# FFN-in of an encoder step as a one-level Strassen product

## The chip, the cores and the metric

The kernel runs on one core of one Trainium2 chip. The metric is device microseconds of one execution of the program, as the median of several runs. "TensorE" multiplies, "VectorE" and "ScalarE" work element by element, "SP" is the queue that issues the weight loads, and "POOL" sends some outputs. PSUM is the memory that TensorE adds into; the 8 PSUM banks are used here as four slots of two banks.

## The reference, cut to what matters

Two layers over 640 tokens (512 of a prompt, 8 x 16 of running streams), model width 1024, all in float32. Each layer has four residual stages: an FFN, a convolution and pooling mix, cross attention, a second FFN. The change touches the FFNs, four in all:

```python
def swiglu_ffn(h, w_in, w_out):            # w_in 1024 x 5632, w_out 2816 x 1024
    g, u = jnp.split(h @ w_in, 2, axis=-1)
    return (jax.nn.silu(g) * u) @ w_out
...
x = x + 0.5 * swiglu_ffn(rms_norm(x, ffn_norm[l, 0]), ffn_w_in[l, 0], ffn_w_out[l, 0])
```

## The kernel before

**Arithmetic.** Float32 products are made of three passes. Every operand is split into a high half of a shorter format and the low half that is left, and a product is high x high + high x low + low x high. ScalarE makes a high half (a copy with rounding), VectorE the low half (a subtraction). The step `split(h)` does this for a weight tile of 1024 rows x 128 columns: `split` on ScalarE at L399, on VectorE at L692. The activations are kept transposed, 128 channels on the partitions and 640 tokens along the free axis, as two halves of 320 tokens, since a bank holds 512 columns.

**Items.** The work of TensorE is a written list of items. A `token_item` takes one 128-column weight tile, loops over the 8 chunks of the inner dimension, the three passes and the two token halves, and so issues 48 matmuls of 128 x 128 weights and 320 columns into one PSUM slot; L1149 in `three_passes` is the line of all of them. Items go round the four slots. VectorE empties each slot and counts `item_done`.

**Weights.** SP loads 1 MB (256 columns of the 1024 rows) into one of two `raw` units. `W` holds four split tiles; the split for item h + 4 is written right behind the work on item h on both engines, so the splits run four items ahead. SP reloads a unit when its two tiles are split (`freed`).

**An FFN** goes over its 22 column tiles in three groups of 8, 8 and 6. For two gate and two up tiles (`gate_up`) VectorE multiplies each by the reciprocal root of the mean square, `rstd` (`scaled`, L723), ScalarE applies silu (L478), VectorE multiplies gate by up (L793), and both make the halves of the hidden tile `H`. Then eight items (`update`, L802) multiply the group's hidden tiles by w_out and add half of them to the residual `xT`. While the last group's updates run, ScalarE and VectorE make the next stage's input `X`, the residual times the gains in two halves (L405, L698), and the sum of squares (L411, L707). The mean over channels is two matmuls against a constant (`norm_item`); TensorE does it behind the first item of the stage, and VectorE and ScalarE turn it into `rstd` (L716, L718, L425) while TensorE goes on.

Each engine works its list strictly in order, and waits on semaphore counts. `c.take(name)` is a wait for the next count, `c.own()` a wait for the engine's own last instruction.

## Time and profile before

| | |
|---|---|
| median of 3 runs | 2807.03 us (2804.76 to 2807.26) |
| the profiled execution | 2807.61 us |
| its span, first to last instruction | 2805.5 us |
| TensorE busy, matmuls | 2709.6 us, 18747 instructions |
| VectorE busy | 1296.7 us, 1509 instructions |
| ScalarE busy | 813.8 us, 976 instructions |
| mean granted clock of TensorE | 0.989 of 2.4 GHz |
| loaded from memory | 236.02 MB, 87 GB/s |

Busy time is the time in which an engine has an instruction under way. Matmuls overlap in the pipeline, so the time of a stretch of them divided by their number is what one costs, not the duration of one. In the rows, PEld is TensorE's weight load, DVE is VectorE, ACT is ScalarE, and SPq is the queue of SP; "[1.95 <-ACT W L399]" behind an instruction is the idle time before it and what ended it.

### The profile page before, as it was taken

How to read it: one execution, taken by the hardware profiler on the slowest of the kernel's cores; microseconds unless marked ns; L12 is line 12 of the kernel's file. 1: busy time of each engine (PE TensorE's matmuls, PEld its weight loads, DVE VectorE, ACT ScalarE, POOL GpSimd, SP SyncE). 2: the span in 40 equal slices, each digit the busy share in tenths (PEclk: the TensorE clock that was granted, in tenths of full speed). 3: DMA queues.
4: the chain of work that ended last, by engine and by line, in shares of the span. 5: the costliest groups of instructions: out<-in, count | busy, mean ns of one | idle time of the engine just before them, and what ended most of it. 6: DMA issues, size and time to landing. Idle time of an engine off the chain costs nothing.

```text
span 2805.5 us, 43019 instructions
## 1 busy us (share of the span) xinstructions
PE 2709.6 (97%) x18747; PEld 2661.5 (95%) x18747; DVE 1296.7 (46%) x1509; ACT 813.8 (29%) x976; POOL 57.3 (2%) x115
## 2 busy tenths in 40 slices
PE   7999999999987999999999999999999789999998
PEld 7999999999976999999999999999999589999998
DVE  6333335765553533333553333367555434433335
ACT  4212223213353321222332121232234533212123
POOL 1000000010000000000000000001000000000000
PEclk9999999999999999999999999999999999999999
DMA  4222222222336222222222222222224442222221
GB/s 148 79 76 76 76 72 64 78 63 76 117 128 221 69 80 78 71 78 69 71 83 77 75 76 75 68 83 65 76 76 138 174 139 83 76 76 76 76 68 61
DMA packets 211517, 246.23 MB, mean 88 GB/s; under 512 B 5910, under 2 KB 200178, under 8 KB 211330
## 3 DMA queue, kind: packets, MB, share of 16 engines
q1 hardware_dynamic: 205280, 234.37, 25.4%
q0 software_dynamic: 3728, 5.35, 0.6%
q10 hardware_dynamic: 2322, 3.77, 0.4%
q8 instruction: 148, 2.42, 0.4%
q14 instruction: 39, 0.32, 0.0%
HBM read 236.02 MB, written 7.44 MB: 87 GB/s over the span
## 4 chain that ended last, share of the span: by engine, by line
PE 91%; DVE 5%; DMA 2%; ACT 2%; issue 0%; DVEq 0%; ACTq 0%; SPq 0%
PE psum L1149 88%; PE psum L1178 1%; DMA raw<-in_cache_mem_k 1%; DMA raw<-in_cache_mem_v 1%; DVE W L692 1%; PE psum L1404 1%; DVE Mf L880 0%; PE psum L1173 0%; DVE X L1050 0%; PE psum L1384 0%; ACT Mf L605 0%; ACT Mf L629 0%; DVE Mf L723 0%; DVE Mf L1134 0%; DVE sqsum L707 0%
## 5 line engine op out<-in xcount | busy, mean ns | idle before, releaser
L1149 PE MATMUL psum<-X,W 128*128 128x320 f32 x10752 | 1593.2, 310 | 13.3 <-DVE stage L908 9.7
L1149 PEld LDWEIGHTS psum<-X,W 128*128 128x128 f32 x10752 | 1585.6, 189 | 15.8 <-DVE stage L908 10.2
L1149 PE MATMUL psum<-H,W 128*128 128x320 f32 x5760 | 848.8, 309 | 5.0 <-DVE H L1093 2.8
L1149 PEld LDWEIGHTS psum<-H,W 128*128 128x128 f32 x5760 | 845.5, 188 | 7.2 <-DVE H L1093 3.2
L692 DVE TENSOR_TENSOR W<-raw,W 128x1024 fp32r<-128x1024 f32 x384 | 470.5, 1225 | 310.8 <-ACT W L399 300.6
L399 ACT ACTIVATE W<-raw 128x1024 fp32r<-128x1024 f32 x384 | 407.4, 1061 | 456.9 <-DVE xT L802 369.1
L723 DVE TENSOR_TENSOR Mf<-psum,rstd 128x640 f32<-128x640 f32 x216 | 178.1, 824 | 501.5 <-PE psum L1149 489.8
L431 ACT ACTIVATE H<-Mf 128x640 fp32r<-128x640 f32 x104 | 76.7, 738 | 615.6 <-DVE Mf L793 477.6
L802 DVE SCALAR_TENSOR_TENSOR xT<-psum,xT 128x640 f32<-128x640 f32 x128 | 105.5, 824 | 319.2 <-PE psum L1149 319.2
L478 ACT ACTIVATE Mf<-Mf 128x640 f32<-128x640 f32 x88 | 65.1, 739 | 398.4 <-DVE Mf L723 396.1
L728 DVE TENSOR_TENSOR H<-Mf,H 128x640 fp32r<-128x640 f32 x120 | 99.1, 826 | 101.6 <-ACT H L431 89.2
L405 ACT ACTIVATE X<-xT,parl 128x640 fp32r<-128x640 f32 x72 | 59.8, 831 | 228.6 <-DVE xT L802 227.2
L1149 PE MATMUL psum<-W,X 128*128 128x256 f32 x768 | 95.1, 284 | 4.3 <-DVE X L986 3.2
L1149 PEld LDWEIGHTS psum<-W,X 128*128 128x128 f32 x768 | 93.0, 192 | 5.2 <-DVE Mf L723 3.7
L698 DVE SCALAR_TENSOR_TENSOR X<-xT,parl,X 128x640 fp32r<-128x640 f32 x72 | 63.7, 884 | 62.4 <-ACT X L405 61.7
L793 DVE TENSOR_TENSOR Mf<-Mf 128x640 f32<-128x640 f32 x88 | 72.6, 825 | 9.2
L359 POOL DMA_DIRECT2D out<-stage x64 | 33.0, 523 | 1784.8 <-DVE stage L908 1784.8
L707 DVE TENSOR_TENSOR sqsum<-sqsum,Mf 128x640 f32<-128x640 f32 x63 | 52.0, 825 | 6.6
L411 ACT ACTIVATE Mf<-xT 128x640 f32<-128x640 f32 x63 | 46.7, 741 | 4.9 <-DVE sqsum L707 3.0
L1178 PE MATMUL psum<-ident,Mf 128*128 128x128 f32 (+3 forms) x248 | 36.6, 291 | 11.5 <-DVE Mf L1099 4.9
L1178 PEld LDWEIGHTS psum<-ident,raw 128*128 128x128 f32 x256 | 32.0, 156 | 15.8 <-DMA raw<-in_cache_mem_k 8.7
L1178 PEld LDWEIGHTS psum<-ident,Mf 128*128 128x128 f32 (+3 forms) x248 | 29.8, 145 | 16.6 <-DVE Mf L1099 8.1
(117 smaller groups left out, 691.7 us busy)
## 6 DMA issues: line engine op xcount, KB each, us to landing
raw<-in_ffn_w_in SPq DMA_DIRECT2D x88, 1024.0 KB, 5.1
raw<-in_ffn_w_out SPq DMA_DIRECT2D x32, 1024.0 KB, 5.2
raw<-in_mix_w_in SPq DMA_DIRECT2D x16, 1024.0 KB, 5.5
raw<-in_xattn_wkv SPq DMA_DIRECT2D x16, 1024.0 KB, 5.5
raw<-in_cache_mem_k SPq DMA_DIRECT2D x16, 1024.0 KB, 4.9
raw<-in_cache_mem_v SPq DMA_DIRECT2D x16, 1024.0 KB, 4.9
raw<-in_ffn_w_out SPq DMA_DIRECT2D x16, 768.0 KB, 4.5
raw<-in_mix_w_out SPq DMA_DIRECT2D x8, 1024.0 KB, 5.2
```

The source lines that it names most:

```text
L399: nc.scalar.activation(w_half(0, h), raw_half(h), ACT.Copy).then_inc(S["w_hi"], 1)
L405: nc.scalar.activation(X[:, 0, m, :], xT[:, m, :], ACT.Copy, scale=parl[:, gcol + m:gcol + m + 1])\
L431: nc.scalar.activation(out, v, ACT.Copy).then_inc(S["hid_hi"], 1)
L478: nc.scalar.activation(gate[e], gate[e], ACT.Silu).then_inc(S["gate_silu"], 1)
L692: TT(w_half(1, h), raw_half(h), w_half(0, h).bitcast(f32), ALU.subtract).then_inc(s, 1)
L698: nc.vector.scalar_tensor_tensor(out=X[:, 1, m, :], in0=xT[:, m, :], scalar=parl[:, gcol + m:gcol + m + 1], in1=X[:, 0, m, :].bitcast(f32) ...
L723: TT(two(out), tok(slot_of(n)), two(rstd[:, :]), ALU.mult).then_inc(s, 1)
L728: TT(hidden(1, chunk), v, hidden(0, chunk).bitcast(f32), ALU.subtract).then_inc(s, 1)
L793: TT(val[e], val[e], gate[e], ALU.mult).then_inc(s, 1)
L802: nc.vector.scalar_tensor_tensor(out=x, in0=tok(slot_of(n)), scalar=scale, in1=x, op0=ALU.mult, op1=ALU.add).then_inc(s, 1)
L1149: last = mm(out, lhs(a, o), rhs(b, o), start=(k == 0 and n == 0), stop=(k == K - 1 and n == 2))
L1178: return nc.tensor.transpose(out, in_, ident[0:k, 0:k])
```

## The change

FFN-in is computed as a 2 x 2 block product with seven block multiplications instead of eight. The blocks of the weights are the two halves of the inner dimension (rows 0 to 511 and 512 to 1023) against two neighbouring column tiles; those of the activations are the same inner halves against the two token halves. A **pair** is two gate tiles and the two up tiles that belong to them, which share the activations: each **product** (step 0 to 6) is 4 inner chunks x 3 passes x 2 (gate, up), 24 matmuls of 320 columns, into the two banks of one slot.

The activations' seven operands, the **forms** (B11, B21, N2, N1, T3, B22, T4: quarters of the scaled residual, their differences and sums, each in two halves), are made once for each FFN. 16 of their 22 low-half steps lie in the preceding stage's updates (`forms_of`), the late ones behind these (`late_forms`: T3, B22) and in the first pair (`last_values`, `last_form`: T4). They take the place of `X` there and lie partly over memory that other stages use. The weights' operands are quarters of `raw` and four sums, which VectorE adds behind the splits of steps 0, 1 and 2 of the next pair. SP loads a pair as two inner halves, each in two issues of 512 KB; unit 0 is free after step 3's split, unit 1 after step 6's.

In PSUM the products use three of the slots: A (products 0, 2, 4, 6 add up there), B (1), C (3, 5); A alternates between two slots from pair to pair. ScalarE copies A after product 0 (`middle` into mid1), A after product 2 (mid2) and C after product 3 (mid5), and VectorE adds B, A and C to these copies (`combine`); a product that adds to a slot waits for the copy (`m_copied`), and product 6 waits until VectorE has read A. `rstd` is applied to the gate alone in the first two groups, where the update multiplies the output by it (`scaled_update`), and to gate and up in the third (`both`). The pooling and convolution inputs are loaded (`mix_rows`) during the last group instead of at the layer's start, and the slots and counters are numbered anew. `load`, `three_passes` and the other stages' arithmetic stay.

The core of the diff: the loads, ScalarE's pair, the weight sums, VectorE's forms and pair, TensorE's pair, the update of the first two groups.

```diff
+            def load_rows(l, w, col, u):
+
+                for e in range(2):
+                    sp.dma_start(raw[:, u, e * 1024:(e + 1) * 1024].rearrange("p (k n) -> p k n", n=256),
+                                 ffn_w_in[ds(l, 1), w, u * 512:(u + 1) * 512, ds(col + e * DFF, 256)]
+                                 .rearrange("a (k p) n -> p (a k) n", p=P)).then_inc(S[f"raw_full{u}"], 16)
+                    c.note(f"raw_full{u}", 16)
+
+            def freed(u):
+
+                if used[u]:
+                    sp.wait_ge(S["w_ready"], used[u])
+                    c.settle()
...
-                    for i in range(1 if w == 0 and g == 0 else 0, k // 2):
+                    for i in range(0, k // 2):
                         for u in range(2):
-                            freed()
-                            load(u, w_in(l, w, i * 256 + (g0 * P + u * DFF)))
+                            freed(u)
+                            load_rows(l, w, i * 256 + g0 * P, u)
+                        used[0], used[1] = ring[0] + 4, ring[0] + STEPS
+                        ring[0] += STEPS
...
+            def pair(l, w, i, A, C, h, first):
+
+                c.take("prod_ready")
+                if first:
+                    act.wait_ge(S["sq_added"], 7 * (4 * l + 3 * w + 1))
+                middle(mid1, A, 1)
+                split(h + 4)
+                c.take("prod_ready")
+                if first:
+                    rms()
+                    last_form()
+                split(h + 5)
+                silu(mid1)
+                c.take("prod_ready")
+                middle(mid2, A, 3)
+                split(h + 6)
+                result_hi(mid1, 2 * i, 0)
+                c.take("prod_ready")
+                middle(mid5, C, 2)
+                split(h + 7)
+                c.take("prod_ready")
+                split(h + 8)
+                silu(mid5, -1.0)
+                c.take("prod_ready")
+                split(h + 9)
+                result_hi(mid5, 2 * i + 1, 1)
+                silu(mid2)
+                c.take("prod_ready")
+                split(h + 10)
+                result_hi(mid2, 2 * i, 1)
+                silu(last_res)
+                result_hi(last_res, 2 * i + 1, 0)
+                c.note("hid_ready", 4)
+
+            def update(m, h, gcol=None, more=True, forms=False):
 
                 c.take("item_ready")
...
                 c.take("w_hi")
                 s = step("w_ready")
                 TT(w_half(1, h), raw_half(h), w_half(0, h).bitcast(f32), ALU.subtract).then_inc(s, 1)
+                strassen, at = weights_at(h)[0:2]
+                if strassen and at < 3:
+                    for out, a, b in (((blocks(wsum), quarter(0, 1), quarter(0, 0)),),
+                                      ((quarter(0, 1), quarter(0, 1), quarter(1, 1)),
+                                       (quarter(0, 0), quarter(0, 0), quarter(0, 1))),
+                                      ((quarter(1, 0), quarter(1, 0), quarter(0, 0)),))[at]:
+                        s = step("sum_made")
+                        TT(out, a, b, ALU.add).then_inc(s, 1)
...
+            def forms_of(m, gcol):
+
+                k = m % 4
+                if m < 4:
+                    s = step("diff_made")
+                    TT(diff[m % 2], xT[:, m, 0:HT], xT[:, m, HT:T], ALU.subtract).then_inc(s, 1)
+                    form_lo(F_B11, k, xT[:, m, 0:HT], gain(gcol, m))
+                    form_lo(F_N1, k, diff[m % 2], gain(gcol, m))
+                else:
+                    c.take("b12_made")
+                    s = step()
+                    nc.vector.scalar_tensor_tensor(out=value(F_T3, k), in0=xT[:, m, HT:T], scalar=gain(gcol, m),
+                                                   in1=value(F_T3, k), op0=ALU.mult, op1=ALU.subtract).then_inc(s, 1)
+                    s = step("q_made")
+                    nc.vector.scalar_tensor_tensor(out=value(F_T4, k), in0=xT[:, k, 0:HT], scalar=gain(gcol, k),
+                                                   in1=value(F_T3, k), op0=ALU.mult, op1=ALU.add).then_inc(s, 1)
+                    form_lo(F_B21, k, xT[:, m, 0:HT], gain(gcol, m))
+                    form_lo(F_N2, k, value(F_T4, k), -1.0)
+
+            def late_forms(gcol):
+
+                c.take("xn_hi")
+                s = step("xn_ready")
+                TT(form(F_T3)[:, 1, :, :], value(F_T3, 0, 4).rearrange("p (k t) -> p k t", k=4),
+                   form(F_T3)[:, 0, :, :].bitcast(f32), ALU.subtract).then_inc(s, 1)
+                for k in range(4):
+                    form_lo(F_B22, k, xT[:, 4 + k, HT:T], gain(gcol, 4 + k))
...
+            def combine(buf, s_, prod, mid):
+
+                dve.wait_ge(S["prod_ready"], prod)
+                dve.wait_ge(S["m_copied"], mid)
+                s = step("psum_read")
+                TT(two(buf), tok(s_), two(buf), ALU.add).then_inc(s, 1)
...
+            def pair(w, i, A, B, C, h, first, both):
+
+                n = pairs_done[0]
+                pairs_done[0] += 1
+                split(h + 4)
+                if first:
+                    last_values(G_FFN[w])
+                combine(mid1, B, STEPS * n + 2, 3 * n + 1)
+                if first:
+                    first_item(I_FFN[w], 1)
+                    last_form()
+                normed(mid1, 0, both)
+                split(h + 5)
+                gated_up(mid1, mid1[:, HT:T], 1.0)
+                split(h + 6)
+                result_lo(mid1, 2 * i, 0)
+                split(h + 7)
+                combine(mid5, A, STEPS * n + 5, 3 * n + 3)
+                normed(mid5, 1, both)
+                split(h + 8)
+                gated_up(mid5, mid5[:, HT:T], -1.0)
+                combine(mid2, C, STEPS * n + 6, 3 * n + 2)
+                normed(mid2, 1, both)
+                split(h + 9)
+                result_lo(mid5, 2 * i + 1, 1)
+                gated_up(mid2, mid2[:, HT:T], 1.0)
+                dve.wait_ge(S["prod_ready"], STEPS * n + 7)
+                s = step("gate_f32")
+                if both:
+                    nc.vector.scalar_tensor_tensor(out=two(last_res), in0=tok(A), scalar=-1.0,
+                                                   in1=rstd[:, 0:HT].unsqueeze(1).broadcast_to([P, 2, HT]),
+                                                   op0=ALU.mult, op1=ALU.mult).then_inc(s, 1)
+                else:
+                    nc.vector.scalar_tensor_tensor(out=last_res[:, 0:HT], in0=bank(A, 0, 0, HT), scalar=-1.0,
+                                                   in1=rstd[:, 0:HT], op0=ALU.mult, op1=ALU.mult).then_inc(s, 1)
+                split(h + 10)
+                result_lo(mid2, 2 * i, 1)
+                if both:
+                    gated_up(last_res, last_res[:, HT:T], 1.0)
+                else:
+                    gated_up(last_res, bank(A, 1, 0, HT), -1.0)
+                result_lo(last_res, 2 * i + 1, 0)
+
...
+            def product(s, h, out, start, ready=None):
+
+                c.take("w_ready")
+                for k in range(4):
+                    if ready:
+                        pe.wait_ge(S["xn_ready"], ready(k))
+                    for n, (a, b) in enumerate(((0, 0), (0, 1), (1, 0))):
+                        for e in range(2):
+                            last = mm(bank(out, e, 0, HT), w_half(a, h)[:, e * 4 + k, :], form(FORMS[s])[:, b, k, :],
+                                      start=(start and k == 0 and n == 0), stop=(k == 3 and n == 2),
+                                      skip_group_check=not start)
+                last.then_inc(S["prod_ready"], 1)
+
+            def pair(w, i, A, B, C, h, first):
+
+                n, v = pairs_done[0], c.value("xn_ready")
+                pairs_done[0] += 1
+                ready = (lambda k: v + 2 * k + 1, lambda k: v + 9 + 2 * k, lambda k: v + 10 + 2 * k,
+                         lambda k: v + 2 * k + 2, lambda k: v + 17, lambda k: v + 18 + k,
+                         lambda k: v + N_FORM) if first else (None,) * STEPS
+                if i < 2:
+                    c.take("item_done")
+                else:
+                    pe.wait_ge(S["hid_ready"], c.value("hid_ready") - 4)
+                product(0, h, A, True, ready[0])
+                if i == 0:
+                    c.take("item_done")
+                else:
+                    pe.wait_ge(S["psum_read"], 3 * n - 2)
+                product(1, h + 1, B, True, ready[1])
+                if first:
+                    norm_item(I_FFN[w])
+                pe.wait_ge(S["m_copied"], 3 * n + 1)
+                product(2, h + 2, A, False, ready[2])
+                if i == 0:
+                    c.take("item_done")
+                else:
+                    pe.wait_ge(S["psum_read"], 3 * n)
+                product(3, h + 3, C, True, ready[3])
+                pe.wait_ge(S["m_copied"], 3 * n + 2)
+                product(4, h + 4, A, False, ready[4])
+                pe.wait_ge(S["m_copied"], 3 * n + 3)
+                product(5, h + 5, C, False, ready[5])
+                pe.wait_ge(S["psum_read"], 3 * n + 2)
+                product(6, h + 6, A, False, ready[6])
+                c.note("hid_ready", 4)
+                if first:
+                    c.note("xn_ready", N_FORM)
...
+            def scaled_update(m, n, h):
+
+                c.take("item_ready")
+                scaled(last_res, n)
+                s = step()
+                nc.vector.scalar_tensor_tensor(out=xT[:, m, :], in0=last_res, scalar=0.5, in1=xT[:, m, :],
+                                               op0=ALU.mult, op1=ALU.add).then_inc(s, 1)
+                split(h + 4)
```

## Rows read from the trace of the kernel before

**Rows 1.** the page's line of engines: busy us, share of the span, instructions.
```profile
PE 2709.6 (97%) x18747; PEld 2661.5 (95%) x18747; DVE 1296.7 (46%) x1509; ACT 813.8 (29%) x976; POOL 57.3 (2%) x115
```

**Rows 2.** the chain that ended last: start us, us, what, matmuls in it.
```profile
38.49 458.17 PE psum L1149 x3120
...
952.74 464.64 PE psum L1149 x3168
```

**Rows 3.** VectorE's groups by shape: busy us, mean ns of one, idle before.
```profile
L692 DVE TENSOR_TENSOR W<-raw,W 128x1024 fp32r<-128x1024 f32 x384 | 470.5, 1225 | 310.8 <-ACT W L399 300.6 <-DVE H L728 0.5
...
L723 DVE TENSOR_TENSOR Mf<-psum,rstd 128x640 f32<-128x640 f32 x216 | 178.1, 824 | 501.5 <-PE psum L1149 489.8 <-ACT rstd L425 9.5
...
L698 DVE SCALAR_TENSOR_TENSOR X<-xT,parl,X 128x640 fp32r<-128x640 f32 x72 | 63.7, 884 | 62.4 <-ACT X L405 61.7
...
L870 DVE TENSOR_TENSOR Mf<-psum,rstd 128x320 f32<-128x320 f32 x8 | 3.9, 491 | 0.3
```

**Rows 4.** ScalarE's groups by shape, same columns.
```profile
L399 ACT ACTIVATE W<-raw 128x1024 fp32r<-128x1024 f32 x384 | 407.4, 1061 | 456.9 <-DVE xT L802 369.1 <-PE psum L1149 64.4 <-PE psum L1178 4.7
...
L478 ACT ACTIVATE Mf<-Mf 128x640 f32<-128x640 f32 x88 | 65.1, 739 | 398.4 <-DVE Mf L723 396.1 <-PE psum L1149 2.3
...
L581 ACT ACTIVATE X<-psum 128x512 fp32r<-128x512 f32 x16 | 9.6, 599 | 1.0
...
L581 ACT ACTIVATE X<-psum 128x1024 fp32r<-128x1024 f32 x8 | 8.2, 1027 | 0.7
...
L563 ACT ACTIVATE X<-memT,parl 128x256 fp32r<-128x256 f32 x16 | 8.1, 509 | 8.7 <-PE psum L1149 8.2
```

**Rows 5.** timeline inside layer 0's second FFN: start us, us, instruction.
```profile
967.37 1.23 DVE L692 TENSOR_TENSOR W<-raw,W 128x1024 fp32r<-128x1024 f32 x1 [1.95 <-ACT W L399]
...
968.69 0.37 SPq L255 DMA_DIRECT2D raw<-in_ffn_w_in  x1
...
968.70 0.82 DVE L723 TENSOR_TENSOR Mf<-psum,rstd 128x640 f32<-128x640 f32 x1
...
969.63 0.82 DVE L793 TENSOR_TENSOR Mf<-Mf 128x640 f32<-128x640 f32 x1
...
970.54 0.74 ACT L431 ACTIVATE H<-Mf 128x640 fp32r<-128x640 f32 x1 [3.20 <-DVE Mf L793]
...
971.31 0.83 DVE L728 TENSOR_TENSOR H<-Mf,H 128x640 fp32r<-128x640 f32 x1 [0.86 <-ACT H L431]
```

**Rows 6.** the page's DMA issues: KB each, us to landing.
```profile
raw<-in_ffn_w_in SPq DMA_DIRECT2D x88, 1024.0 KB, 5.1
```

**Rows 7.** timeline after that FFN's norm statistics, VectorE and ScalarE.
```profile
953.64 4.15 DVE L718 RECIPROCAL sqsum<-sqsum 128x640 f32<-128x640 f32 x1
...
957.95 1.28 ACT L425 ACT_TABLE_LOAD   x1 [9.68 <-DVE sqsum L718]
...
959.24 0.74 ACT L425 ACTIVATE rstd<-sqsum 128x640 f32<-128x640 f32 x1
...
960.01 0.82 DVE L723 TENSOR_TENSOR Mf<-psum,rstd 128x640 f32<-128x640 f32 x1 [2.22 <-ACT rstd L425]
```

**Rows 8.** timeline of the prologue: the first instruction on the normalized input.
```profile
16.71 1.69 ACT L405 ACTIVATE X<-xT,parl 128x640 fp32r<-128x640 f32 x2 [1.15 <-DVEq L753]
```

**Rows 9.** TensorE's timeline around two idle times; granted clock behind each.
```profile
562.94 9.88 PE L1149 MATMUL psum<-X,W 128*128 128x320 f32 x48 [4.86 <-DVE stage L908]
...
849.00 1.07 PE L1404 MATMUL psum<-raw,Mf 128*32 128x256 f32 x16 [2.34 <-DMA raw<-in_cache_mem_v]
...
563.00:567.00 4.00, 4.00 (x15) 4.00 (x16) 3.72 (x8) 0.00 (x0) 3.54 (x7) 0.50 0.08 19
...
849.00:850.00 1.00, 1.00 (x16) 0.41 (x16) 0.00 (x0) 0.00 (x0) 0.00 (x0) 1.00 1.00 414
```

**Rows 10.** TensorE's groups by shape: weights repeated, weights changed each time.
```profile
L1149 PE MATMUL psum<-W,X 128*128 128x256 f32 x768 | 95.1, 284 | 4.3 <-DVE X L986 3.2 <-DVE W L692 1.1
...
L1149 PE MATMUL psum<-X,H 128*128 128x256 f32 x192 | 24.3, 284 | 0.0
```

More of the change, by code:

```diff
@@ L60 @@
 N_LAYER = 2 * N_FFN + N_MIX + N_ATT
[L62 removed]
+SKIPS = (FFN_OUT[2], I_ATT + A_WO, I_FFN[1] + FFN_OUT[2])
 N_PRO = 8
@@ L327, in _ @@
                 ffn_loads(l, 1)
-                for u in range(2 if l + 1 < DEPTH else 0):
-                    freed()
-                    load(u, w_in(l + 1, 0, u * DFF))
         @block.gpsimd
@@ L394, in split @@
             def split(h):
-                if h % 2 == 0:
-                    c.take(f"raw_full{(h // 2) % 2}", 16)
+                strassen, u, half, opens = weights_at(h)
+                if strassen and u < 2:
+                    c.take(f"raw_full{u}", 32)
+                elif strassen and u in (2, 5):
+                    c.take("sum_made", 3 if u == 2 else 1)
+                elif opens:
+                    c.take(f"raw_full{u}", 16)
                 c.own()
@@ L468, in _ @@
             split(3)
-            def gate_up(q, h0, first):
-                for e in range(2):
-                    c.take("item_ready")
-                    if first and e == 0:
-                        rms()
-                    c.take("item_done")
-                    c.own()
-                    nc.scalar.activation(gate[e], gate[e], ACT.Silu).then_inc(S["gate_silu"], 1)
-                    c.did("gate_silu")
-                    split(h0 + 4 + e)
-                for e in range(2):
-                    c.take("item_ready")
-                    c.note("item_done")
-                    hidden_hi(hidden(0, q(e)), val[e])
-                    split(h0 + 6 + e)
@@ L487, in update, with middle, silu @@
-            def update(m, h, gcol=None, more=True):
+            def middle(out, s, seen):
+                before = c.value("hid_ready")
+                if before:
+                    act.wait_ge(S["hid_ready"], before - 4 + seen)
+                c.own()
+                nc.scalar.activation(two(out), tok(s), ACT.Copy).then_inc(S["m_copied"], 1)
+                c.did("m_copied")
+            def silu(buf, sign=1.0):
+                c.take("gate_f32")
+                c.own()
+                nc.scalar.activation(buf[:, 0:HT], buf[:, 0:HT], ACT.Silu, scale=sign).then_inc(S["gate_silu"], 1)
+                c.did("gate_silu")
@@ L771, in _, with first_item @@
             c.n["item_ready"] = N_PRO
[L773 to L775 removed]
+            def first_item(n, taken=2):
+                c.take("item_ready", taken)
                 rms(n)
                 c.take("rstd_ready")
[L779 to L795 removed]
@@ new lines, in ffn @@
+            def ffn(l, w, last=False):
+                h = l * H_LAYER + (H_FFN0, H_FFN1)[w]
+                A, B, C = in_slots(w)
+                late_forms(G_FFN[w])
+                for g, k in enumerate(GROUPS):
+                    for i in range(0, k // 2):
+                        pair(w, i, A[i % 2], B, C, h, g == 0 and i == 0, g == 2)
+                        h += STEPS
+                    n = I_FFN[w] + FFN_OUT[g]
+                    for m in range(KC):
+                        if g < 2:
+                            scaled_update(m, n + m, h + m)
+                        elif last:
+                            update(m, n + m, h + m, 0.5, None, False)
+                            add_square(m)
+                            if m < 4:
+                                split(h + m + 4)
+                        else:
+                            update(m, n + m, h + m, 0.5, (G_MIX, G_NEXT)[w], True, w == 1)
@@ new lines, in ffn @@
+            def ffn(l, w):
+                h = l * H_LAYER + (H_FFN0, H_FFN1)[w]
+                A, B, C = in_slots(w)
+                c.take("item_done")
+                for g, k in enumerate(GROUPS):
+                    hid = c.value("hid_ready")
+                    for i in range(0, k // 2):
+                        pair(w, i, A[i % 2], B, C, h, g == 0 and i == 0)
+                        h += STEPS
+                    if g < 2:
+                        pe.wait_ge(S["hid_ready"], c.value("hid_ready") - 4)
+                    else:
+                        pe.wait_ge(S["psum_read"], 3 * pairs_done[0] - 2)
```

378 lines of the change are left out of this document (236 added, 142 removed).

## The prediction

> **What bounds the kernel now.** I read the engines' busy times first: TensorE is busy for 97% of the span, VectorE for less than half of it [rows 1]. A share says nothing of a stage, so the chain that ended last comes next. It crosses each of the four FFNs in one TensorE piece, with no other engine between its first and last matmul: 3120 matmuls in 458.17 us, 3168 in 464.64 us [rows 2]. That is 0.1467 us a matmul, and the FFNs hold nothing but matmuls on their path. What is taken from TensorE there is gained, as long as VectorE and ScalarE stay behind the matmuls. So the question of this change is how near they come, and the rows to read next are the durations of one instruction of each kind on these two [rows 3, 4], and what passes between the end of one and the start of the next that waits for it [rows 5]: 0.10 us from VectorE to itself, 0.03 from ScalarE to VectorE (and to itself), 0.09 from VectorE to ScalarE or to SP's queue.
>
> **What it removes.** Four column tiles cost 4 x 48 = 192 matmuls today and 7 x 24 = 168 after. There are 11 such pairs in an FFN, 44 in all: 1056 matmuls, at 0.1467 us each **154.9 us**. A product is 24 matmuls, 3.52 us, and a pair 24.64 us.
>
> **What it adds to VectorE, per pair.** Seven splits and four weight sums of 1024 columns, 1.225 us each as the split is; three combines of 640 columns from PSUM, 0.824; twelve of 320 columns (three norms, four gate-times-up, four low halves, one last norm), 0.491 [rows 3]. With 0.10 us between them: 11 x 1.325 + 3 x 0.924 + 12 x 0.591 = 24.4 us. Today the same four tiles take four splits, four normings, two gate products and two low halves, 12.7 us. So VectorE alone fits under the 24.64 us of TensorE by 0.2 us, and any wait in its order is a wait of the pair.
>
> **The waits in its order.** VectorE and ScalarE take turns, each strictly in its listed order. I follow the loop from the end of one `middle(mid1)` to the next. A 320-column ScalarE step is 0.739 less 320 x 0.84 ns, 0.47 us; a middle (640 columns from PSUM) lies between the rows for 512 and 1024, 0.71 us [rows 4].
> (1) ScalarE's `split(h+4)` 1.09, then VectorE's half of it, the combine and the norm of mid1: 0.03 + 1.225 + 0.10 + 0.824 + 0.10 + 0.491 = 2.77. Together 3.86.
> (2) ScalarE must do silu, `middle(mid2)` and `split(h+6)` before VectorE can do the latter: 0.09 + 0.50 + 0.74 + 1.06, then 0.03 + 1.225. Together 3.65.
> (3) That split frees raw unit 1, whose reload the next pair's step 1 needs: SP 0.09, the load 5.1 us [rows 6], ScalarE's `split(h+8)` 0.03 + 1.06, hand-over 0.03. Together 6.31. I take two half-loads to land like one whole one; the queue spends 0.37 us on one issue [rows 5].
> (4) VectorE from `split(h+8)` to the last gate-times-up: three splits and three sums, 1.225 each, one combine 0.824, seven of 0.491, and thirteen gaps: 12.9.
> (5) ScalarE's last `result_hi` and the next `middle(mid1)`: 0.09 + 0.50 + 0.71 = 1.30.
> The sum is **28.0 us**, and TensorE cannot start product 2 of the next pair before its end, since this product adds to the bank that the copy reads. It needs only 24.64. So TensorE waits 3.4 us in every pair once the loop binds. Bounds from both sides: 0 when the waits are hidden (VectorE's 24.4 us fit), and 3.4 us plus what the clock adds (below); I take 3.4, since each link of the loop is a wait written in the order and each duration has a row.
>
> **Group by group.** Before each FFN-out VectorE has time (3.2 us of work in an item of 48 x 0.1467 = 7.04 us), so a group begins unlagged and its last pair has no sums behind it.
> Second group, four pairs: in the first pair VectorE is tied to TensorE up to `split(h+7)`, which starts 8.9 us after the end of product 1; then 4.2 us to `split(h+8)`, 12.9 and 1.3: 27.3 against 24.6, a wait of 2.7. Two more of 3.4: **9.5 us**.
> Third group, three pairs with up normed too: three norms of 640 columns instead of 320 lie in the loop (0.333 us each): 3.7 + 4.4, and some 1.2 where the FFN-out of six chunks comes to the last two of them before they are made: **9.2 us**.
> First group. The norm statistics now stand after product 1, and ScalarE makes the late forms before it copies mid1. VectorE comes to the last output item 1.9 us late, since the items with sums and forms cost it 7.2 to 8.5 us. It updates 2.1 us after product 0 began; ScalarE's forms, square and split for that item end at 6.7, the late forms (1280 columns, 1.28, and four of 320 with a gain, 0.59 each) at 10.3, mid1 at 11.1, where product 2 could have begun at 8.1: 3.0 us. Then VectorE ends `split(h+4)` at 13.4, four `last_values` (a gain for each channel makes 640 columns 884 ns and 320 so 551 [rows 3]) and the combine at 16.9, and only now takes the statistics: add 0.9, reciprocal 4.15, table load and square root 2.2 [rows 7], T4's high half 1.28 and low half 1.5, norm 0.6; ScalarE's silu and `middle(mid2)` end at 29.2, and product 4 waits for them from 18.2 on: 11 us. Today the same reciprocal and root stand behind three 7 us items. Part (3) to (5) from the end of `split(h+6)` at 31.5 then give 52.0 for mid1 of the second pair, against 46.9: 5.1 us. With two more of 3.4 the group costs **26 us** where it follows the attention output (twice).
> For layer 1's first FFN these items are 36 matmuls, 5.28 us, and VectorE needs 5.9 us in items 1 to 3 and 7.2 to 8.6 in 4 to 6: it is 9 us late instead of 1.9, **33 us**.
> For layer 0's first FFN all forms lie in the prologue. They begin at 16.7 [rows 8], and VectorE has 18 us of forms, four splits and four sums 10.6, two copies 2.7, seven square sums 6.5 and small copies 1.2: with a wait or two it is 56.6 on the clock. ScalarE's late forms (3.6) and mid1 follow, and product 2 starts near 61.1, where today the matmuls after the statistics start at 38.5 [rows 2]: 22.6 late in place of 3.0, **46 us**.
>
> **What costs nothing.** The second operation of `scaled_update` (0.92 us, 64 times) fits in the 7.04 us items; without that cover it is 59 us. The moved `mix_rows` loads have seven items of 5.28 us to land. ScalarE's work per pair (seven splits, three middles, eight steps of 320 columns) is 13.9 us: it matters only by its place in the loop. The extra semaphore waits I count at nothing: their hand-overs are in the gaps.
>
> **The sum.** Stalls: 26 + 26 + 33 + 46 in first groups, 4 x 9.5, 4 x 9.2: 206 us. The profiled execution took 2807.61 us around its span of 2805.5, 2.1 us that stay; the median of the runs is 0.6 us lower, which is left in. 2807.6 - 154.9 + 206 = 2858.7, rounded to **2860 us**, 1.9% slower.
>
> **The rivals.**
> *TensorE stays the bound (faster).* VectorE's 24.4 us fit into 24.64, and if the load of unit 1 and ScalarE's turns hide, only the starts cost: 14.1 us each for four first pairs, 7 and 20 more for layer 1 and the prologue, 83 us, giving 2736. With these starts and what else I count, the pair decides at about 26.4 us: there the 32 pairs that follow another in their group lose 1.6 us less each, 51 us in all, and nothing is gained or lost. The Trainium skill's "Perfetto Trace Analysis" (Identifying the Most-Contended Engine) would have one judge TensorE by the busy share of its weight loads. By that rule the 95% in this trace [rows 1] says TensorE, and the sum would be 2807.6 - 154.9 = 2652.7 with nothing given back. Against it stand the rows: no wait of today's trace says what happens when VectorE's cover of 12 us per four tiles shrinks to 0.2.
> *The clock falls at the stalls (slower still).* After 4.86 us of idleness 48 matmuls took 9.88 us instead of 7.2 (48 at 0.1467, and the last one's end), at a granted clock of 0.50 (the lower level, 1.2 GHz); after 2.34 us the clock stayed at 1.00, the upper level of 2.4 GHz [rows 9]. A repeated wait of 3.4 us lies between. If it halves the clock, products 2 and 3 take 2.7 us more, and the loop over them (product 2, product 3, `middle(mid5)`, `split(h+7)`, then VectorE to the end) becomes 30 us instead of 27.3: 2 us over the loop above, 32 times, 64 us: 2922. The Trainium skill warns of this pattern in "TensorE: Matmul & The Clock Gate" (HAM oscillation): pauses that come in every tile make the array run its next matmuls cold each time. No FFN in this trace pauses, so only the mixing stage's one row bears on it.
> *The products run slower.* Each matmul now changes its weights. The score items do so already: 24.3 us for 192 matmuls of 256 columns, against 95.1 for 768 where weights repeat [rows 10], 126.6 and 123.8 ns. At 2.8 ns on 7392 matmuls this is 21 us if TensorE were the bound, 2674; in my loop it hides in the waits.
>
> **Chances and range.** My loop 0.56, with its own range 2815 to 2895 (a link of 0.5 us is 16 us); the clock 0.16, to 2930; TensorE stays the bound, wholly or nearly (the slower products within it), 0.22, mostly 2670 to 2795; between them, no change, 0.06. Two runs of this kernel differ by 0.1%, so 0.2% either way is taken as no difference. For 8 in 10 the range is 2770 to 2915. Slower 0.72, same 0.06, faster 0.22.
>
> **What would show it.** Pairs 28 us apart inside a group, and TensorE's idle time put down to `middle` copies at product 2; VectorE busy for some 78% of these stretches (24.4 us less 26 gaps, of 28), with waits for ScalarE at the splits of h+4, h+6, h+7 and h+8; a gap of some 11 us in each first pair before product 4; matmuls of the FFN-in at 7392. I am wrong if pairs come every 25 us (the waits hide), if unit 1's load lands before VectorE asks, or if granted clocks of 0.5 fill the pairs.

## The result, and the profile after

The changed kernel took 2908.5 us (median of 4 runs, 2904.3 to 2910.09) against 2807.15 us of the kernel before beside it: a ratio of 1.0361, 95% interval 1.0343 to 1.0379. It is slower by 3.6%, where 1.9% was forecast. That lies inside the range of 2770 to 2915, with 6.5 us to spare, but above the 2815 to 2895 of the loop alone. Its profiled span is 2906.7 us, 101.2 us longer than before.

The page's line of engines [rows 1], and the chain's shares by engine and by line:

```profile
PE 2631.5 (91%) x17691; PEld 2570.2 (88%) x17691; DVE 1875.9 (65%) x2301; ACT 1114.3 (38%) x1480; POOL 57.4 (2%) x115
...
PE 56%; DVE 25%; ACT 9%; DMA 6%; issue 2%; DVEq 0%; SPq 0%; ACTq 0%
```

TensorE has 1056 matmuls less and is busy 78 us less, not 155. VectorE, absent from the FFN stretches of the chain before [rows 2], is now a quarter of the chain. The groups of instructions say where the time stands (columns as in [rows 3]):

```profile
L1541 PE MATMUL psum<-XF,W 128*128 128x320 f32 x7392 | 1163.6, 321 | 185.7 <-ACT F L596 157.8 <-DVE memT L996 11.8 <-DVE W L858 9.6
...
L858 DVE TENSOR_TENSOR W<-raw,W 128x1024 fp32r<-128x1024 f32 x472 | 578.5, 1226 | 230.4 <-ACT W L481 206.6 <-DVE F L1026 0.5 <-DVE F L1024 0.5
...
L1017 DVE TENSOR_TENSOR F<-psum,F 128x640 f32<-128x640 f32 x132 | 108.9, 825 | 25.4 <-PE psum L1541 10.5 <-DVE W L858 0.5 <-DVE F L1032 0.5
...
L596 ACT ACTIVATE F<-psum 128x640 f32<-128x640 f32 x132 | 93.2, 706 | 107.3 <-PE psum L1541 101.7
```

The 7392 matmuls of FFN-in (L1541) stood idle for 185.7 us, 157.8 of them for `middle` (L596). And they were busy for 1163.6 us, where 7392 x 0.1467 is 1084.4: 79 us more. So -154.9 + 185.7 + 79.2 = +110, of 101 measured; the kernel before had some 10 us of such waits at its own start (3.61 and 6.12 us, where its first matmuls wait for weights and for the statistics). VectorE's split, its combine and ScalarE's copy last as long as forecast (1.225, 0.824, 0.71).

TensorE's timeline over layer 0's two FFN starts, and at 237.39 the start of a second group: start us, us, what, matmuls, and the wait before them.

```profile
61.70 10.04 PE L1541 MATMUL psum<-XF,W 128*128 128x320 f32 x48 [9.65 <-ACT F L596]
78.54 19.17 PE L1541 MATMUL psum<-XF,W 128*128 128x320 f32 x120 [6.80 <-ACT F L596]
101.36 26.43 PE L1541 MATMUL psum<-XF,W 128*128 128x320 f32 x168 [3.66 <-ACT F L596]
131.51 26.44 PE L1541 MATMUL psum<-XF,W 128*128 128x320 f32 x168 [3.72 <-ACT F L596]
160.58 20.65 PE L1541 MATMUL psum<-XF,W 128*128 128x320 f32 x120 [2.62 <-ACT F L596]
...
237.39 31.84 PE L1541 MATMUL psum<-XF,W 128*128 128x320 f32 x216
...
979.37 7.20 PE L1541 MATMUL psum<-XF,W 128*128 128x320 f32 x48
...
990.14 7.30 PE L1541 MATMUL psum<-XF,W 128*128 128x320 f32 x48 [2.50 <-ACT F L596]
1008.59 19.98 PE L1541 MATMUL psum<-XF,W 128*128 128x320 f32 x120 [11.15 <-ACT F L596]
1031.41 24.91 PE L1541 MATMUL psum<-XF,W 128*128 128x320 f32 x168 [2.84 <-ACT F L596]
1059.64 26.43 PE L1541 MATMUL psum<-XF,W 128*128 128x320 f32 x168 [3.32 <-ACT F L596]
1089.55 20.41 PE L1541 MATMUL psum<-XF,W 128*128 128x320 f32 x120 [3.48 <-ACT F L596]
```

Every pair that follows another in its group stops at product 2, for 2.5 to 3.9 us; the first pair of a second or third group does not (237.39). The whole trace has 20 stretches of 168 matmuls between two such stops: four take 24.9 us, thirteen some 26.4 and three 27.4 to 27.7. The windows view tells what sets the two apart: from:to and length, the engines' busy time, then TensorE's granted clock, the DMA share and GB/s.

```profile
101.36:131.51 30.15, 26.43 (x168) 26.17 (x168) 21.87 (x26) 13.33 (x19) 0.00 (x0) 0.94 0.23 70
131.51:160.58 29.07, 26.44 (x169) 26.18 (x169) 21.86 (x26) 13.35 (x19) 0.00 (x0) 0.93 0.24 75
...
131.60:134.00 2.40, 2.40 (x13) 2.40 (x14) 1.28 (x2) 2.02 (x2) 0.00 (x0) 0.72 0.86 290
134.00:137.00 3.00, 3.00 (x16) 3.00 (x16) 2.76 (x4) 0.60 (x2) 0.00 (x0) 0.65 0.00 0
137.00:140.00 3.00, 3.00 (x22) 3.00 (x22) 1.45 (x2) 2.11 (x3) 0.00 (x0) 1.00 0.00 0
...
1031.50:1034.00 2.50, 2.50 (x17) 2.50 (x18) 1.38 (x2) 2.02 (x2) 0.00 (x0) 1.00 0.83 288
```

After the wait that ends at 131.51 the clock falls from the upper level towards the lower (means of 0.72 and 0.65 over 2.4 and 3 us) and is back at 137; after the one that ends at 1031.41 it stays up. VectorE is busy 21.9 us in a pair, 73 and 75% of it.

The loop of one pair, on the engines' timeline, from the end of `middle(mid1)` (130.76 + 0.70) to the next:

```profile
132.59 1.23 DVE L858 TENSOR_TENSOR W<-F,W 128x1024 fp32r<-128x1024 f32 x1 [1.42 <-ACT W L481]
...
134.81 0.49 DVE L1026 TENSOR_TENSOR F<-F,rstd 128x320 f32<-128x320 f32 x1
...
136.87 0.71 ACT L596 ACTIVATE F<-psum 128x640 f32<-128x640 f32 x1 [1.06 <-PE psum L1541]
137.61 1.06 ACT L481 ACTIVATE W<-raw 128x1024 fp32r<-128x1024 f32 x1
138.71 1.23 DVE L858 TENSOR_TENSOR W<-raw,W 128x1024 fp32r<-128x1024 f32 x1 [1.48 <-ACT W L481]
...
140.02 0.92 SPq L336 DMA_DIRECT2D raw<-in_ffn_w_in  x2
...
145.39 1.06 ACT L481 ACTIVATE W<-raw 128x1024 fp32r<-128x1024 f32 x1 [3.13 <-DMA raw<-in_ffn_w_in]
...
146.48 1.23 DVE L858 TENSOR_TENSOR W<-raw,W 128x1024 fp32r<-128x1024 f32 x1 [0.23 <-ACT W L481]
...
158.71 0.49 DVE L1032 SCALAR_TENSOR_TENSOR F<-psum,F 128x320 f32<-128x320 f32 x1
159.24 0.47 ACT L551 ACTIVATE H<-F 128x320 fp32r<-128x320 f32 x1 [2.05 <-DVE F L1032]
...
159.82 0.70 ACT L596 ACTIVATE F<-psum 128x640 f32<-128x640 f32 x1
```

The five legs measure 3.84 (to 135.30), 4.64 (to 139.94), 6.54 (to 146.48), 12.72 (to 159.20) and 1.32 us, 29.06 together, where 3.86, 3.65, 6.31, 12.9 and 1.30 were forecast. The one that is off is the second: ScalarE came to `middle(mid2)` and waited 1.06 us for product 2, which ran at the lower clock.

### The profile page after: what moved, and what is told of

Read it like the earlier page. It is cut to its first block, busy times and chain, and to the rows that moved or that the text cites. A ratio compares the mean times of both kernels' runs of the same rounds, so it can differ in the third digit from the quotient of the medians.

```text
span 2906.7 us, 43256 instructions
## 1 busy us (share of the span) xinstructions
PE 2631.5 (91%) x17691; PEld 2570.2 (88%) x17691; DVE 1875.9 (65%) x2301; ACT 1114.3 (38%) x1480; POOL 57.4 (2%) x115
## 3 DMA queue, kind: packets, MB, share of 16 engines
q1 hardware_dynamic: 206688, 234.38, 24.9%
## 4 chain that ended last, share of the span: by engine, by line
PE 56%; DVE 25%; ACT 9%; DMA 6%; issue 2%; DVEq 0%; SPq 0%; ACTq 0%
PE psum L1450 39%; PE psum L1541 14%; DVE W L858 8%; DVE raw L866 5%; DMA raw<-in_ffn_w_in 4%; ACT W L481 3%; DVE F L1032 2%; ACT F L596 2%; DVE F L1017 2%; PE psum L1486 1%; DVE H L1039 1%; ACT XF L499 1%; DMA raw<-in_cache_mem_k 1%; ACT H L551 1%; DMA raw<-in_cache_mem_v 1%
## 5 line engine op out<-in xcount | busy, mean ns | idle before, releaser
L1541 PE MATMUL psum<-XF,W 128*128 128x320 f32 x7392 | 1163.6, 321 | 185.7 <-ACT F L596 157.8
L1541 PEld LDWEIGHTS psum<-XF,W 128*128 128x128 f32 x7392 | 1150.5, 198 | 198.5 <-ACT F L596 169.6
L481 ACT ACTIVATE W<-raw 128x1024 fp32r<-128x1024 f32 x472 | 501.3, 1062 | 739.5 <-DVE F L956 366.2
L858 DVE TENSOR_TENSOR W<-raw,W 128x1024 fp32r<-128x1024 f32 x472 | 578.5, 1226 | 230.4 <-ACT W L481 206.6
L1450 PE MATMUL psum<-XF,W 128*128 128x320 f32 x2304 | 347.6, 312 | 10.0 <-DVE F L1208 10.0
L1450 PEld LDWEIGHTS psum<-XF,W 128*128 128x128 f32 x2304 | 342.9, 190 | 11.4 <-DVE F L1208 10.5
L551 ACT ACTIVATE H<-F 128x320 fp32r<-128x320 f32 (+1 forms) x192 | 95.1, 495 | 301.3 <-DVE F L1032 153.8
L866 DVE TENSOR_TENSOR raw<-raw 128x1024 f32<-128x1024 f32 x132 | 161.7, 1225 | 4.5
L596 ACT ACTIVATE F<-psum 128x640 f32<-128x640 f32 x132 | 93.2, 706 | 107.3 <-PE psum L1541 101.7
L1017 DVE TENSOR_TENSOR F<-psum,F 128x640 f32<-128x640 f32 x132 | 108.9, 825 | 25.4 <-PE psum L1541 10.5
L1450 PE MATMUL psum<-W,XF 128*128 128x256 f32 x768 | 95.1, 284 | 4.0 <-DVE XF L1286 3.2
L1450 PEld LDWEIGHTS psum<-W,XF 128*128 128x128 f32 x768 | 93.0, 192 | 4.8 <-DVE F L956 3.7
```

The costliest lines, as they stand in the source:

```text
L481: nc.scalar.activation(w_half(0, h), raw_half(h), ACT.Copy).then_inc(S["w_hi"], 1)
L551: nc.scalar.activation(out, v, ACT.Copy).then_inc(S["hid_hi"], 1)
L596: nc.scalar.activation(two(out), tok(s), ACT.Copy).then_inc(S["m_copied"], 1)
L858: TT(w_half(1, h), raw_half(h), w_half(0, h).bitcast(f32), ALU.subtract).then_inc(s, 1)
L866: TT(out, a, b, ALU.add).then_inc(s, 1)
L1017: TT(two(buf), tok(s_), two(buf), ALU.add).then_inc(s, 1)
```

## The experiments

In all of them "the changed kernel" is the one above, at 2908.5 us. "Product matmuls" are the 7392 of FFN-in. In brackets behind a time stand its ratio to the kernel before and the 95% interval of that.

**Two weight sums, one at a time.** Both cost VectorE 1.225 us in each pair; only their places differ. The first lies in the time in which the loop waits for unit 1's load, the last in leg 4.

```diff
-                    for out, a, b in (((blocks(wsum), quarter(0, 1), quarter(0, 0)),),
+                    for out, a, b in ((),
...
-                                      ((quarter(1, 0), quarter(1, 0), quarter(0, 0)),))[at]:
+                                      ())[at]:
```

Without the first sum:

> The first of the four weight sums of a pair is left out, and step 4 takes an unsummed quarter of unit 1 in its place, so 1.33 us of VectorE's work per pair goes, at a point that lies beside the reload of unit 1. The changed kernel takes 2908.5 us. Theory (the loop of turns between ScalarE and VectorE through the reload sets the pair): VectorE only comes earlier to a split that waits for the reload anyway, 0 to 0.3 us per pair, so 2898 to 2908. Rival (the amount of VectorE's work sets the pair): 1.33 us in each of the 32 pairs that follow another, 43 us, so about 2866, and the same as leaving out another sum.

Without the last sum:

> The last of the four weight sums of a pair (behind step 2's split) is left out, and step 5 takes the unsummed quarter, so again 1.33 us of VectorE's work goes, now at a point behind the reload, in the loop. Theory (the loop): 1.33 us less in each of 32 pairs, 43 us, and since TensorE's wait falls from some 3.2 to 1.9 us its clock may stay up and give another 1 us per pair: 2830 to 2866, well below the kernel without the first sum. Rival (the amount of VectorE's work): the same time as without the first sum, about 2866.

Measured 2899.34 us (1.0327, 1.0312 to 1.0342) without the first, 2835.58 (1.01, 1.0084 to 1.0117) without the last: 9 and 73 us off, for the same 44 instructions. So it was the place in the loop that decided, not VectorE's total. The 73 us is more than 32 x 1.325 = 42: busy time of the product matmuls fell too, from 1163.6 to 1131.6 us.

**A shorter load.** Unit 1 gets 640 of its 1024 KB.

```diff
+                    if short[0] and (u, e) == (1, 1):
+                        sp.dma_start(raw[:, 1, 1024:1280], ffn_w_in[ds(l, 1), w, 512:640, ds(col + DFF, 256)]
+                                     .rearrange("a p n -> p (a n)")).then_inc(S["raw_full1"], 16)
```

> From the second pair on, unit 1 gets only 640 of its 1024 KB: the up half's rows but the first 128 are left out, and old weights stay there. The load lands some 2 us earlier. Theory (loop): VectorE waited only 0.2 to 0.95 us for this reload's split in the two pairs read, so 0.2 to 1 us in 32 pairs, 2876 to 2902. Rival (the reload is what binds the pair): 1.8 us in each, 58 us, about 2850.

Measured 2877.46 us (1.0249, 1.0234 to 1.0265), 31 less, at the theory's lower end: the load is a link, not the whole of the wait.

**Filling the wait.** Before product 2 TensorE issues 18 matmuls on operands that are ready, into a bank that product 3 starts anew. It leaves nothing out.

```diff
+                if i > 0:
+                    pe.wait_ge(S["w_ready"], c.value("w_ready") + 1)
+                    pe.wait_ge(S["psum_read"], 3 * n)
+                    for _ in range(18):
+                        mm(bank(C, 0, 0, HT), w_half(0, h + 2)[:, 0, :], form(FORMS[2])[:, 0, 0, :], start=True, stop=True)
                 pe.wait_ge(S["m_copied"], 3 * n + 1)
                 product(2,
```

> Before product 2 of each pair that follows another, TensorE does 18 matmuls more into a slot that is free there and overwritten behind (2.6 us, in the time in which it would wait); nothing else changes. Theory (the clock falls at the wait and product 2 then takes 5.2 instead of 3.5 us, which costs the loop some 1 us): granted clock from 0.953 to 0.98 or more, 20 to 32 pairs shorter by 1 to 1.6 us, 2860 to 2890. Rival (the slow clock hides in the loop's other waits): no change, 2905 to 2912. Were TensorE the bound, 32 x 2.6 = 84 us more, 2992.

Measured 2872.48 us (1.0234, 1.0218 to 1.0249), 36 less, with more work. TensorE's timeline and a window behind a filled wait, to be read against 131.51 above:

```profile
125.95 2.80 PE L1569 MATMUL psum<-XF,W 128*128 128x320 f32 x18
129.90 24.90 PE L1541 MATMUL psum<-XF,W 128*128 128x320 f32 x168 [1.15 <-ACT F L596]
...
130.00:133.00 3.00, 3.00 (x21) 3.00 (x22) 1.90 (x2) 2.00 (x2) 0.00 (x0) 1.00 0.68 231
```

The pair starts anew after 28.69 us (101.21 to 129.90), at a clock of 1.00, where it took 30.15. So the fall of the clock lengthens the loop itself by about 1 us a pair (36/32). The granted clock of the whole run rose from 0.953 to 0.971 only, not to the 0.98 that I expected: behind some filled waits the matmuls were still slow (168 in 26.30 us from 296.71 on, after 2.46 us of waiting).

**ScalarE's order.** The next pair's `middle(mid1)` and first split go ahead of the last silu and `result_hi`, so that product 2 no longer waits for VectorE's last three steps.

```diff
                 result_hi(mid2, 2 * i, 1)
+                if after is not None:
+                    opening(after, h + STEPS, 4)
                 silu(last_res)
                 result_hi(last_res, 2 * i + 1, 0)
```

> ScalarE's list is changed in one place: the next pair's copy of mid1 and its split stand before the last silu and the last high half of this pair, not behind them; all work stays. Theory (TensorE waits at product 2 because this copy stands at the end of the loop): the wait at product 2 goes in the second pair of a group, what is left is VectorE's own pace of some 27 us a pair, and TensorE meets it later and less, so 2800 to 2840. Rival (VectorE's pace sets the pair, and the place of the copy only names the wait): the wait moves to product 4 or 6, 2890 to 2908.

Measured 2824.7 us (1.0062, 1.0047 to 1.0077): 84 of the 101 us are gone, with every instruction still there. Idle before the product matmuls fell from 185.7 to 125.8 us, their busy time from 1163.6 to 1135.2.

**The statistics first.** In the first pair VectorE takes the norm statistics before `split(h+4)`, and the forms B22 and T4 come later.

```diff
+                if first:
+                    c.take("item_ready")
+                    rms(I_FFN[w])
                 split(h + 4)
-                if first:
-                    last_values(G_FFN[w])
                 combine(mid1, B, STEPS * n + 2, 3 * n + 1)
-                if first:
-                    first_item(I_FFN[w], 1)
-                    last_form()
...
+                if first:
+                    b22_forms(G_FFN[w])
                 split(h + 5)
+                if first:
+                    last_values(G_FFN[w])
...
                 split(h + 6)
+                if first:
+                    last_form()
```

> In the first pair of each FFN VectorE takes the norm statistics (add, reciprocal) before its split and the late B22 halves, and both engines make T4 after mid2's copy and not before; all work stays. Theory (product 4 waits 11 us for a silu that stands behind the statistics and T4): product 4 waits some 2 us, 8 to 9 us less in each of the four first pairs, 2868 to 2880. Rival (the first pair's work on VectorE is what counts, its order is not): the second pair waits longer instead, 2895 to 2908.

Measured 2888.45 us (1.0289, 1.0273 to 1.0304): 20 less, under the 28 to 40 that I expected. TensorE's timeline in layer 0's second FFN:

```profile
996.27 3.78 PE L1551 MATMUL psum<-XF,W 128*128 128x320 f32 x24 [0.63 <-ACT F L596]
1003.58 5.31 PE L1551 MATMUL psum<-XF,W 128*128 128x320 f32 x24 [3.52 <-ACT F L596]
...
1024.05 27.07 PE L1551 MATMUL psum<-XF,W 128*128 128x320 f32 x168 [4.03 <-ACT F L596]
```

The 11.15 us became 0.63 + 3.52, but the second pair's wait grew from 2.84 to 4.03, in part as the rival had it, and the 168 matmuls behind it take 27.07 us for 24.91. Over the whole run the idle time before the product matmuls fell by 20 us (185.7 to 165.7) and their busy time stayed (1163.6 to 1163.0).

**Both moves.**

> Both reorderings together; all work stays. Theory: the gains add up, since the one concerns the pairs that follow another and the other the first pairs, 2765 to 2810, about the kernel before (2807) or a little under it. Rival (VectorE's work per pair): 2880 to 2905.

Measured 2806.16 us (0.9993, 0.9984 to 1.0003): as before the change. The gains add up: 84 and 20 us alone, 102 together.

**Sums on POOL.** The first and the last sum move to the idle engine.

```diff
+                        nc.gpsimd.tensor_tensor(blocks(wsum), quarter(0, 1), quarter(0, 0), ALU.add)\
+                            .then_inc(S["pool_made"], 1)
...
+                        nc.gpsimd.tensor_tensor(quarter(1, 0), quarter(1, 0), quarter(0, 0), ALU.add)\
+                            .then_inc(S["pool_made"], 1)
```

> The first and the last of the four weight sums of each pair go from VectorE to POOL; all work stays, in the order of the changed kernel. Theory: like the kernels without the one and the other sum (2899 and 2836 against 2908), together 2825 to 2850, if POOL's sum of 1024 columns takes no more than some 5 us (its scaling of 1024 columns took 2.8 us in the prologue of before). Rival (POOL and VectorE take the same data's path in turns, or POOL is late): VectorE's instructions beside POOL's get longer, or the splits of steps 4 and 5 wait for POOL, 2880 and more.

Measured 2955.08 us (1.0524, 1.0508 to 1.054): 47 slower than the changed kernel. The timeline of one pair's two sums, and a VectorE group:

```profile
148.99 2.41 POOL L451 TENSOR_TENSOR F<-raw 128x1024 f32<-128x1024 f32 x1 [21.33 <-DVE W L881]
149.31 0.82 DVE L1039 TENSOR_TENSOR F<-psum,F 128x640 f32<-128x640 f32 x1 [0.41 <-PE psum L1563]
150.17 1.57 DVE L1048 TENSOR_TENSOR F<-F,rstd 128x320 f32<-128x320 f32 x1
...
155.97 2.41 POOL L455 TENSOR_TENSOR raw<-raw 128x1024 f32<-128x1024 f32 x1 [4.57 <-DVE raw L888]
...
155.99 2.73 DVE L1054 SCALAR_TENSOR_TENSOR F<-F 128x320 f32<-128x320 f32 x1
...
L1054 DVE SCALAR_TENSOR_TENSOR F<-F 128x320 f32<-128x320 f32 x144 | 142.6, 990 | 15.0
```

POOL takes 2.41 us for what VectorE does in 1.225, and a VectorE step of 0.49 us that starts beside it ends only 0.34 us after POOL: 2.73. The step at 150.17 likewise takes 1.57 for 0.49. The combine at 149.31, which reads one operand from PSUM, ran beside POOL's sum and kept its 0.82. Over the whole run VectorE is busy for 1882.8 us, 7 more than in the changed kernel, though 88 sums (108 us) were taken from it: the steps beside POOL lost all that the sums had saved, and some of these steps lie in the loop.

**The two links that are left.** On top of both moves: unit 1 is loaded by column tile, the first tile as soon as step 5's split is made (early); ScalarE makes the splits of steps 6 and 0 before the copies mid2 and mid5 (swap); both (full).

```diff
+                        for t in range(2):
+                            if i:
+                                used[1] = ring[0] - 1 + t
+                            freed(1)
+                            load_rows(l, w, i * 256 + g0 * P, 1, t)
...
+                split(h + 6)
                 middle(mid2, A, 3)
-                split(h + 6)
...
+                split(h + 7)
                 middle(mid5, C, 2)
-                split(h + 7)
```

Early:

> The version with ScalarE's order and the statistics moved (2806.2 us), plus: unit 1 is loaded by column tile, its first tile as soon as step 5's split is made, its second after step 6's. In that version's trace VectorE's pair of 27.5 us holds 3.9 us of waits, 1.6 of them at the split of step 1, put down to the load. Theory (the load is one of the links in series of the loop): the 1.6 us go, 32 times, 51 us: 2735 to 2775. Rival (VectorE's 24.4 us and ScalarE's turns set the pair, the load is late only because nothing asks for it sooner): within 15 us of 2806. Second rival (rows of 512 bytes instead of 1024 land later): not under 2800.

Swap:

> The version with ScalarE's order and the statistics moved (2806.2 us), plus: ScalarE makes the splits of steps 6 and 0 before its copies mid2 and mid5 instead of behind them. VectorE's waits there are 0.53 and 0.71 us in that version's trace. Theory (unit 1's reload hangs on the split of step 6 and stays the last link): only the 0.53 us in front of the reload goes, 32 times, 17 us: 2780 to 2800, and VectorE's wait at the split of step 1 grows by the other 0.7. Rival (VectorE's time sets the pair): 1.24 us 32 times, 40 us: 2755 to 2775.

Full:

> Both edits together. Theory (after them VectorE has only 1.0 us of waits left in a pair: 27.5 - 1.6 - 1.24 = 24.7, TensorE's own 24.64): 2.8 us 32 times, 91 us, from 2806: 2700 to 2740, 3% below the kernel before, with the granted clock at 0.98 or more. Rival (another link comes up behind these, or a short wait still lowers the clock): 2741 to 2790, with waits over 1 us at product 2.

Measured: early 2783.33 us (0.9907, 0.989 to 0.9924), swap 2795.16 (0.9952, 0.9937 to 0.9966), full 2761.58 (0.9832, 0.9817 to 0.9846), which beats the kernel before by 1.7%. TensorE's timeline of full, first group:

```profile
101.89 24.90 PE L1569 MATMUL psum<-XF,W 128*128 128x320 f32 x168 [1.10 <-ACT F L605]
127.23 24.90 PE L1569 MATMUL psum<-XF,W 128*128 128x320 f32 x168 [0.44 <-ACT F L605]
152.57 10.82 PE L1569 MATMUL psum<-XF,W 128*128 128x320 f32 x72 [0.44 <-ACT F L605]
```

Here pairs come every 25.34 us, 0.7 over TensorE's own 24.64, and the matmuls run at full speed (24.90). Swap's time came out as its theory had it, though the wait at the split of step 1 grew by 0.14 us only (1.60 to 1.74) and not by 0.7. Early took off 23 us and full 45, where 51 and 91 were expected: I had read VectorE's waits from one pair of the first group and multiplied them by 32. With both moves made, the second pair of a group waits 1.0 us at most (TensorE's timeline of that kernel, a second group, where the second pair does not stop at all):

```profile
224.13 56.60 PE L1558 MATMUL psum<-XF,W 128*128 128x320 f32 x384
282.62 25.28 PE L1558 MATMUL psum<-XF,W 128*128 128x320 f32 x168 [1.89 <-ACT F L596]
309.69 18.17 PE L1558 MATMUL psum<-XF,W 128*128 128x320 f32 x120 [1.79 <-ACT F L596]
```

Twelve of the 32 pairs are such second pairs. That leaves 20, and the pair of the first group came down from 27.50 to 26.09 us with early and to 25.34 with full: 20 x 1.41 and 20 x 2.16 are 28 and 43 us, an estimate near the 23 and 45 measured.

For full the size fell into the rival's range, and so did a part of what it named: in the third groups product 2 still waits over 1 us.

```profile
416.72 24.91 PE L1569 MATMUL psum<-XF,W 128*128 128x320 f32 x168 [1.38 <-ACT F L605]
443.06 10.83 PE L1569 MATMUL psum<-XF,W 128*128 128x320 f32 x72 [1.43 <-ACT F L605]
```

In the first groups the theory's short waits came from the third pair on (0.4 to 0.8 us); the second waits 1.0 to 1.5.

## Why the prediction was right, point by point

**What bounds it.** Right: VectorE and ScalarE, in turns with the load, took TensorE's place as the bound. The rival by which TensorE stays the bound (2736, or 2652.7 by the busy share of the weight loads) fell at once: that share is 88% after, still the highest but for the matmuls themselves, while the pair is set elsewhere. The rival of slower products fell too: with no stop between them 216 product matmuls take 31.84 us (237.39), 0.147 each as before, so weights that change at each matmul cost nothing here.

**The loop.** Right in its order and in four of five legs to within 0.25 us. That the pair is a chain of waits and not a sum of VectorE's work is shown from four sides: equal work taken out at two places (9 and 73 us), a shorter load (31), a changed order with no work less (84), and, with that order and the statistics moved, an earlier load and two swaps (45).

**The load of unit 1.** Forecast 5.1 us as one whole; it landed 5.4 us after the split that freed it (140.02 to 145.39). A small miss.

**The first groups.** From product 0 to the end of the second pair's `middle(mid1)` I had 52.0 us behind the attention output; it took 52.04 (979.37 to 1031.41); so close a match is luck, since product 2 waited 2.50 us for 3.0 forecast. The gap before product 4 is 11.15 us for 11. In the prologue product 2 was to start near 61.1 and did at 61.70. The rest of these groups was not so near: all four first groups together lost some 154 us where 131 was forecast, the second groups 51 for 38, the third 53 for 37 (slower matmuls included).

**The clock: the term that was mis-sized.** I held the loop and the clock apart as two cases, with 0.16 for the second at 64 us more. Both came at once, so the time lies between the two forecasts of 2860 and 2922: the width of the range holds it, and not the loop's own sum.

The forecast had 206 us of stalls and nothing for slower matmuls. By the lines of engines TensorE is idle for 275.2 us after (2906.7 - 2631.5) and was for 95.9 before (2805.5 - 2709.6): 179 more, so the waits themselves were forecast 27 us too long. It is busy for 78.1 us less and not for 154.9 less: its matmuls took 77 us more. Some 8 of these are the ends of 55 pieces (48 matmuls at full clock take 7.20 us, and 48 x 0.1467 is 7.04); most of the rest goes with the lower clock. 179 + 77 is 256, 50 over the 206: about the 48.5 us between forecast and median.

That is an account of TensorE's time and not yet a cause, since a slower matmul may only fill what would else be a wait. What the clock costs the loop shows in the first and second groups: with a stretch of 24.9 us between them, two stops end 28.0 to 28.2 us apart, as the loop forecast (28.0), with a slower one 28.9 to 30.7. A slower product 2 makes ScalarE's copy wait, which is the 1 us of the second leg. The filler run shows the clock as a cause and not only a companion: 36 us for keeping TensorE at work in the wait. The other 12 or so of the 48.5 are not isolated by any run. The price of 2 us in every pair was too high: it came to about 1.1 (36/32), since the clock does not fall at each wait.

**What costs nothing.** `scaled_update` left no trace of its own: FFN-out after the group still takes 56.48 us for 384 matmuls, 0.1471 each. The moved loads cost nothing either: from the end of layer 0's first FFN to the end of its mixing stage it is 188.2 us after (532.20 to 720.44) and was 188.5 before (496.50 to 685.04). That the added semaphore waits cost nothing is not shown by itself.

## What to carry to other kernels

When an edit takes work from the engine that bounds a stage and gives some to another, do not compare sums of work: follow the loop through every engine and transfer that it crosses, and ask of each instruction whether it lies in the loop. The order on the helper engines can cost nearly as much as the arithmetic saves: here moving two ScalarE steps ahead of two others gave back 84 of 101 us, and with statistics, load and two splits moved as well it was 147 us, for 154.9 of matmuls saved: 3.6% slower became 1.7% faster. A wait read from one pair is not yet the wait of all pairs: read it in every group before multiplying.

## What the runs showed that I had not expected

The length of a wait does not settle whether the clock falls. In the changed kernel a wait of 2.84 us left 168 matmuls at 24.91 us, and the next, 3.32, brought 26.43; without the last sum, waits of 1.55 and then 2.23 us did the same:

```profile
99.97 24.90 PE L1541 MATMUL psum<-XF,W 128*128 128x320 f32 x168 [1.55 <-ACT F L596]
127.10 26.44 PE L1541 MATMUL psum<-XF,W 128*128 128x320 f32 x168 [2.23 <-ACT F L596]
```

What sets the two apart stays open; no run here varied it by itself. And a POOL addition of 2.41 us held up a VectorE step beside it for its whole length, 2.73 us for 0.49, while a step with one operand in PSUM kept its time: an idle engine was no free engine.
